# Weights cast to bf16 inside device memory, ahead of their use, instead of through the weight ring

## The edit

Only the first ten tiles are still cast straight into the ring and stored to `wbf`. GpSimd casts every other tile from `wts` to `wbf` with both ends in device memory, each when the cast ten before it has landed; in the planner these issues stand 5.5 us apart from 45 us on. Every use of such a tile, that of chunk (0, 0) among them, is a load through SyncE's queue, which waits for a free place and for the tile's cast. The planner's durations for the moves are changed too, and with them the orders that it lays out.

```diff
-CAST_US, LOAD_US, CAST_LAT, LOAD_LAT = 3.4, 1.5, 5.0, 2.2
-FIRST_US = [2.0] + [14.0 + 3.4 * i for i in range(RING - 1)]
+CAST_LAT, LOAD_US, LOAD_LAT = 9.0, (3.0, 1.5), 2.2
+FIRST_US = [10.0] + [24.0 + 4.9 * i for i in range(RING - 1)]
+CAST_FROM, CAST_EVERY = 45.0, 5.5
+def cast_at(t):
+    return 0.0 if t < RING else CAST_FROM + CAST_EVERY * (t - RING)
...
+    for t in range(RING, NIT):
+        d.at(d.job("G", ("cast", t), 0.55, rank=0), cast_at(t))
...
-    for it, use in enumerate(uses):
+    for it in range(len(uses)):
         if it >= RING:
-            order["G" if use[0:2] == (0, 0) else "S"].append((freed[it - RING], ("feed", it)))
-        if use[0:2] == (0, 0):
-            order["S"].append((min(first_use[it], came[it] + 0.5) if it >= RING else first_use[it], ("keep", it)))
+            order["S"].append((freed[it - RING], ("feed", it)))
+        else:
+            order["S"].append((came[it], ("keep", it)))
...
-                elif kind == "feed":
-                    load_w(a[0])
+                elif kind == "cast":
+                    t, = a
+                    used = ITEMS[t][2]
+                    w.wait_ge(WL[t % RING], t - RING)
+                    e.dma_start(out=wbf_d[t, :, 0:used], in_=wts_d[t, :, 0:used]).then_inc(*WL[t % RING].tick(t))
...
                     free_place(w, it)
-                    w.wait_ge(WS[FIRST[t] % RING], FIRST[t])
+                    if t < RING:
+                        w.wait_ge(WS[t], t)
+                    else:
+                        w.wait_ge(WL[t % RING], t)
                     e.dma_start(out=ring[it % RING][:, 0:used], in_=wbf_d[t, :, 0:used]).then_inc(*WS[it % RING].tick(("load", it)))
```

More of the change, by code:

```diff
@@ L797, in tile_time, with moved @@
             return math.inf
[L798 to L803, removed]
-        q, t = queue, 0.0
[L806 to L810, removed]
+        return moved(len(uses), [(j.first_tile + i) % NIT for i in range(n)])[1]
+    def moved(first, tiles):
+        q, t = queue, 0.0
+        for i, tl in enumerate(tiles):
+            it = first + i
+            if it < RING:
+                t = FIRST_US[it]
+                continue
+            q = max(q, cast_at(tl) + CAST_LAT, freed[it - RING] + 0.4)
+            q += LOAD_US[q > cast_at(NIT - 1)]
+            t = q + LOAD_LAT
         return q, t
@@ L872, in run_day @@
                     its = list(range(len(uses), len(uses) + n))
-                    copied = max(came[shared_at[j.first_tile + i]] + 3.5 for i in range(n)) if g == 0 and c == 1 else 0.0
-                    queue, there = moved(len(uses), n, (g, c) == (0, 0), copied)
+                    queue, there = moved(len(uses), [(j.first_tile + i) % NIT for i in range(n)])
                     for i, it in enumerate(its):
@@ L921 @@
 ORDER, USES, BANK = run_day(DAY)
-FIRST = {t: it for it, (g, c, t) in enumerate(USES) if (g, c) == (0, 0)}
 class Sig:
@@ L1177, in tile @@
             def tile(it):
-                if USES[it][0:2] == (0, 0):
-                    w.wait_ge(WL[it % RING], it)
+                if it < RING:
+                    w.wait_ge(WL[it], it)
                 else:
@@ L2138, in free_place @@
                 w.wait_ge(by_name[name], key)
-            if USES[was][0:2] == (0, 0):
-                w.wait_ge(WS[was % RING], was)
+            if was < RING:
+                w.wait_ge(WS[was], was)
         def gpsimd(e):
@@ L2149, in load_w @@
             def load_w(it):
-                g, c, t = USES[it]
+                t = USES[it][2]
                 used = ITEMS[t][2]
-                if it >= RING:
-                    free_place(w, it)
-                e.dma_start(out=ring[it % RING][:, 0:used], in_=wts_d[t, :, 0:used]).then_inc(*WL[it % RING].tick(it))
+                e.dma_start(out=ring[it % RING][:, 0:used], in_=wts_d[t, :, 0:used]).then_inc(*WL[it].tick(it))
             def load_xb(g, c, q):
@@ L2277, in sync @@
                     it, = a
-                    used = ITEMS[USES[it][2]][2]
+                    used = ITEMS[it][2]
                     if it == 0:
                         w.wait_ge(XAL[1][3], (0, 3))
-                    w.wait_ge(WL[it % RING], it)
-                    e.dma_start(out=wbf_d[USES[it][2], :, 0:used], in_=ring[it % RING][:, 0:used]).then_inc(*WS[it % RING].tick(it))
+                    w.wait_ge(WL[it], it)
+                    e.dma_start(out=wbf_d[it, :, 0:used], in_=ring[it][:, 0:used]).then_inc(*WS[it % RING].tick(it))
                 elif kind == "feed":
```

## The program it belongs to

```python
def swiglu(x, w_in, w_out):
    g, u = jnp.split(x @ w_in, 2, axis=-1)
    return (jax.nn.silu(g) * u) @ w_out

for layer in range(DEPTH):            # DEPTH = 2
    x = layer_norm(ALPHA * x + 0.5 * swiglu(x, ffn1_w_in[layer], ffn1_w_out[layer]), ...)
    if layer % 2 == 0:                # k = 1: retention
        m, s = retention_mixer(x, pos, ret_states[0], ret_w_in[0], ret_gn_g[0], ret_w_out[0])
    else:                             # k = 4: RG-LRU
        m, cb, h = rglru_mixer(x, conv_states[0], lru_states[0], ...)
    x = layer_norm(ALPHA * x + m, ...)
    x = layer_norm(ALPHA * x + 0.5 * swiglu(x, ffn2_w_in[layer], ffn2_w_out[layer]), ...)
```

## Where the time went without the edit

| what | before |
|---|---|
| time, median of 3 runs | 2976.82 us (2972.37 to 3087.77) |
| the profiled execution | 2973.96 us, span of its slowest core 2972.3 us |
| spans of the 8 cores | 2946.8 to 2972.3 us |
| PE / DVE / ACT / POOL busy | 2859.0 (96%) / 1428.9 (48%) / 1136.9 (38%) / 388.4 us (13%) |
| chain that ended last | PE 85%, DVE 5%, issue 4%, DMA 3% |
| q1 (SyncE), q0 (casting), q10 (ScalarE), share of 16 DMA engines | 39.2%, 22.4%, 7.1% |
| device memory | read 510.04 MB, written 140.20 MB |
| casts `s_wb<-wts` | 176, 10.1 us from issue to landing (median) |
| stores `wbf<-s_wb`; loads `s_wb<-wbf` | 177, 10.2 us; 498 of 512 KB, 4.3 us |

### Its profile

The page is one execution under the profiler, slowest core; times in us unless marked ns, Lnnn a source line. Parts: engine busy times, 40 slices in busy tenths (PEclk is TensorE's granted clock), DMA queues, the critical chain, the costliest instruction groups (busy, mean ns, idle before and its releaser), DMA issues.

```text
span 2972.3 us, 47596 instructions; the slowest of 8 cores (2946.8 to 2972.3 us)
## 1 busy us (share of the span) xinstructions
PE 2859.0 (96%) x16106; PEld 1363.9 (46%) x16416; DVE 1428.9 (48%) x2382; ACT 1136.9 (38%) x1705; POOL 388.4 (13%) x514
## 2 busy tenths in 40 slices
PE   7999999999999998999999999999999999999997
PEld 3444444444444443444444444444444444444453
DVE  1224667452323476564334656655431245766733
ACT  2113344341312555643223444543331136456422
POOL 1001310110010140320000110010000002324300
PEclk9999999999999999999999999999999999999999
DMA  9678895599999998998878766653444434444441
GB/s 216 164 174 171 196 242 155 139 201 234 241 237 241 196 216 181 223 261 252 261 245 274 223 199 213 214 173 131 142 137 148 142 128 130 151 128 134 139 164 61
DMA packets 179481, 555.72 MB, mean 187 GB/s; under 512 B 19632, under 2 KB 22576, under 8 KB 178992
## 3 DMA queue, kind: packets, MB, share of 16 engines
q1 hardware_dynamic: 115472, 387.88, 39.2%
q0 software_dynamic: 28960, 97.66, 22.4%
q10 hardware_dynamic: 34816, 67.12, 7.1%
HBM read 510.04 MB, written 140.20 MB: 219 GB/s over the span
## 4 chain that ended last, share of the span: by engine, by line
PE 85%; DVE 5%; issue 4%; DMA 3%; ACT 1%; POOL 1%; DVEq 0%; SPq 0%; ACTq 0%; POOLq 0%
PE ps L1172 84%; DVE s_reg L2083 1%; DMA s_xb<-xT 1%; DMA s_wb<-wts 1%; DVE s_xa L1803 1%; PE ps L1175 1%; DVE s_xa L1800 1%; DVE s_reg L1800 1%; DVE s_reg L1803 1%; DMA s_xa<-xT 1%; DMA wbf<-s_wb 0%; DMA s_regC<-sret 0%; POOL s_reg L2147 0%; DVE s_fp L1800 0%; PE ps L1171 0%
## 5 line engine op out<-in xcount | busy, mean ns | idle before, releaser
L1172 PE MATMUL ps<-s_xb,s_wb 128*128 128x512 bf16 x7141 | 1623.6, 382 | 61.2 <-DMA s_wb<-wts 15.5
L1172 PEld LDWEIGHTS ps<-s_xb,s_wb 128*128 128x128 bf16 x7296 | 707.7, 98 | 905.7 <-issue 91.4
L1172 PE MATMUL ps<-s_reg,s_wb 128*128 128x512 bf16 x3763 | 857.5, 381 | 14.9 <-DVE s_reg L1800 6.9
L1800 DVE TENSOR_TENSOR s_reg<-ps,s_reg 128x512 bf16<-128x512 f32 x352 | 241.2, 690 | 880.5 <-PE ps L1172 749.7
L1552 ACT ACTIVATE s_reg<-ps 128x512 bf16<-128x512 f32 x520 | 306.7, 597 | 896.9 <-PE ps L1172 892.4
L1172 PEld LDWEIGHTS ps<-s_reg,s_wb 128*128 128x128 bf16 x3856 | 373.8, 98 | 454.8 <-issue 23.2
L1803 DVE SCALAR_TENSOR_TENSOR s_xa<-s_xa,s_pder,ps 128x512 f32<-128x512 f32 x320 | 225.4, 743 | 169.8 <-PE ps L1172 167.5
L1552 ACT ACTIVATE s_xb<-s_xa,s_pder 128x512 bf16<-128x512 f32 x160 | 115.2, 721 | 421.5 <-DVE s_xa L1803 383.6
L2154 POOL DMA_DIRECT2D s_wb<-wts x184 | 99.3, 541 | 1010.9 <-PE ps L1172 752.4
L1552 ACT ACT_TABLE_LOAD x146 | 187.3, 1283 | 71.2 <-PE ps L1172 57.2
L2147 POOL TENSOR_TENSOR s_reg<-s_fp 128x512 bf16<-128x512 f32 x64 | 80.5, 1278 | 467.6 <-DVE s_fp L1800 467.4
(11 more groups left out here) (112 smaller groups left out, 1573.5 us busy)
## 6 DMA issues: line engine op xcount, KB each, us to landing
s_wb<-wbf SPq DMA_DIRECT2D x498, 512.0 KB, 4.3
wbf<-s_wb SPq DMA_DIRECT2D x177, 512.0 KB, 10.2
s_wb<-wts POOLq DMA_DIRECT2D x176, 512.0 KB, 10.1
s_regC<-sret ACTq DMA_DIRECT2D x64, 512.0 KB, 6.1
ret_s<-s_regC ACTq DMA_DIRECT2D x64, 512.0 KB, 7.2
s_xa<-xT SPq DMA_DIRECT2D x16, 512.0 KB, 10.9
yT<-s_xa SPq DMA_DIRECT2D x16, 512.0 KB, 8.9
s_wb<-wbf SPq DMA_DIRECT2D x12, 416.0 KB, 3.4
```

The costliest lines, as they stand in the source:

```text
L1172: return e.matmul(out, lhs, rhs, start=start, stop=stop)
L1800: return e.tensor_tensor(out=out, in0=x, in1=y, op=op)
```

## Forecast, written ahead of the run

The prediction took TensorE to bound the kernel, busy 2859 of 2972 us. With perhaps 3 us of waits gone and others shifting about ten either way, it summed 2977 less 5 to about 2972 us, range 2940 to 3030.

## Timing with the edit

The kernel now needs 19.9% more time.

The kernel after takes 3568.88 us (median of 4 runs, 3558.75 to 3573.11) against 2977.24 us for the one before: a ratio of 1.1989, 95% interval [1.1974, 1.2005]. The profiled execution has spans of 3533.4 to 3568.7 us over the eight cores, so all of them lose alike. A run in which the cores of one die had a lower clock and a longer span counts in the medians of this text, but not in its ratios and intervals.

What follows compares the result with a forecast made beforehand.

Steps and rivals of the forecast that it cites:

- That TensorE bounds the kernel and that a crowded DMA costs nothing: Whole kernel: TensorE busy 2859 of 2972 us; first half: DMA full, TensorE 149.26 of 150 us, so relieving DMA gains nothing.
- That casts would gain a lead and loads would still be in time: Stage 0: casts gain some twenty tiles of lead; loads land in 12.7 us against ten places holding some 35 us.
- That one cast and two loads want 6.5 us of 7, "just as now": Per pair of chunks: cast 3.5 us, loads 1.5 us each, so 6.5 us in some 7 us of TensorE work.
- The small terms: Store-place waits gone, small starting tile waits may shrink: perhaps 3 us; 15.0 us of s_xb waits, others shift about ten either way.
- The rival: Casts inside device memory take 5 us, not 3.5, ten in flight, starving loads: 3040 us; slower by over 2%: 0.11.

## Afterwards

### Why the prediction was wrong

**The main cause.** Casts of float32 weights inside device memory, which the program holds only by the cast ten before, run ahead as far as the DMA engines and the rest of GpSimd's work let them, and take these engines from the loads that TensorE waits for. TensorE waited 479.7 us for loaded weights where it had waited for none before, and the kernel took 3568.88 us instead of 2977.24. With seven eighths of each cast left out, and the orders, the waits and the number of loads as in the change, it took 2977.96 us. With the casts made to follow TensorE's progress (and moved to fitting places in GpSimd's order) it took 3177.4 us, in one run, so that this hold brings back 391 of 592 us. It isn't that casts came late: the loads' queue waited 33.9 us in all for a cast to land. Inside the change itself, from 300 to 450 us, GpSimd stood 235.3 us (counted from before that window) in other work and issued two casts, and there TensorE ran 150 of 150 us.

**That TensorE bounds the kernel and that a crowded DMA costs nothing.** True of the kernel before (149.26 of 150 us busy at a DMA share of 0.97 and 1.02), and wrong as a conclusion. That state was kept by a wait which the change took away: a cast needed a free place in the ring, so casts came at TensorE's own pace, one for two uses. A full DMA with TensorE at 99.5% says that demand just fits, not that there is room.

**That casts would gain a lead and loads would still be in time.** This step failed. The lead was there: from 62 to 208 us ten casts were in flight and one landed every 5.0 us. But the prediction saw in it only the good side. On each DMA engine the casting queue and SyncE's queue take turns packet for packet: 299 packets against 300 from 1110 to 1160 us, 951 against 948 from 100 to 250 us. A cast's packets had grown from 4 KB to 32 KB, since both its ends are contiguous in memory, while a load's stay at 4 KB, so in the first of these stretches loads got 1.09 MB while casts wrote 4.92 MB. A load landed there in 166.2 us (median) against ten places that hold some 35 us of work. In the second, SyncE's queue moved 2.03 MB in all, and TensorE stopped for 135.3 us. The Trainium skill, "DMA: Bandwidth & Descriptors", section "Queues, rings and completion order", says that each DMA engine goes round its queues and serves one whole packet of each before it switches; by that rule, the equal counts and the unequal bytes agree. With the packets cut to one row each, and nothing else changed, the kernel took 3371.99 us: this part is 197 us, and it shows only while casts are not held back (3177.4 us with long packets, 3153.9 to 3191.86 with short ones, once they are).

**That one cast and two loads want 6.5 us of 7, "just as now".** The terms were mis-sized. They had been read where a cast wrote to SBUF and about half of the other moves were stores. With short packets and casts held back, a cast took 3.9 us instead of 3.6 and a load 2.1 instead of 1.6 (750 to 1050 us), 8.0 us for a pair of uses that TensorE does in 6.9; TensorE was busy for 250.43 of 300 us there. In this form the kernel was still 1.0666 times as long as before [1.0605, 1.0728], some 200 us. Part of that lies in the first 450 us, where TensorE was busy 332 us instead of 419 (sums of its windows) and waited 97.7 us for loads. The held casts came there in groups of three together with the loads, so that the DMA was full and idle by turns. How much a better spacing would bring back stays open.

**The small terms.** The sum took 5 us off where the gain that it names is 3 us. Next to 592 us neither matters.

**Why each move became dearer** is argued, not shown. A tile cast and used by two chunks moved four units through device memory before, a unit being 0.524 MB (2 read by the cast of a float32 tile, 1 stored, 1 loaded); now it is five (2 read, 1 written, 2 loaded). TensorE at full pace wants 4 x 0.524 / 6.9 = 304 GB/s of it before, 380 after. From 750 to 1050 us the kernel before moved (2 x 23.13 + 44.40) MB / 300 us = 302 GB/s, all it wanted; the one with short packets and held casts moved (3 x 21.25 + 36.27) / 300 = 333 GB/s, 88% of what it wanted. The Trainium skill, "HBM Reference", section "Specifications (TRN2)", gives some 358 GB/s of memory bandwidth to each core when both cores that share a memory run; 380 is above and 333 below that, so the trace doesn't contradict it. No run separates the memory from the DMA engines' own time.

**The rival was the right one, at about a tenth of its size.** The prediction named as the way to slower that such a cast takes 5 us and ten in flight leave the loads too little, and priced it at 3040 us, 63 us above the kernel before. The 5 us were right: while nothing held the casts back they were issued 5.0 us apart. What was missed is that the missing share isn't spread evenly: the casts take what they want and only the loads go short. It reckoned 0.14 of the demand unmet; loads in fact got 1.09 MB in 50 us, 2 of the some 14 tiles that TensorE would have used.

**Where the 596 us between the two profiled spans lie:** waits for weights grew by 477 us (493.4 against 16.3), TensorE's busy time by 74 us (2933.4 against 2859.0, the same work at a granted clock of 0.62 to 0.74 in the starved windows), and waits on `s_regC` of ScalarE by some 64 us, whose cause wasn't separated. Other waits shrank by some 19 us.

### What to carry to other kernels

A transfer that no longer waits for its consumer needs another brake. A distance in a planner's order is none: the engine issues as soon as its waits are met, and what holds it then is whatever other work happens to stand in front, here up to 235.3 us. So tie bulk background copies to a semaphore of the work that they run ahead of, and look whether this lets them go in groups at the moment when the urgent moves go too. Before moving such a copy, read how many bytes a packet of each queue carries (of its long packets, not the mean of all), because urgent and bulk queues share an engine by packets, and count how many units each tile moves through device memory: a DMA that was 97% busy with nothing waiting had no room here for five units in place of four.

### What the hardware showed that I had not expected

- Equal turns between two busy queues to within one packet in some 300 (299 and 300) and in 3450 (3450 and 3449), with cast packets of 32 KB in the one and 4 KB in the other.
- The same cast of a [128, 2048] tile inside device memory goes in packets of 4 KB where the rows of its destination are padded and of 32 KB where they are not, with 28960 and 10256 packets in all for the queue. One such packet held an engine for some 4.6 us (87.1% of 50 us and 16 engines, over 151 packets).
- A starved TensorE pays twice: after a wait of 25.33 us for a load, 16 matmuls took 6.00 us instead of 3.62 (granted clock 0.65 from 60 to 150 us).
